# Decode attention in eight score tiles with pages turned two units ahead, its ways in and out rebuilt, and S5's powers moved into the first projection

### What is the reference?

```python
def s5_mixer(u, h0_re, h0_im, ...):
    ar = mag * jnp.cos(li * dt); ai = mag * jnp.sin(li * dt)
    zr = ((ar - 1.0) * lr + ai * li) / den; zi = (ai * lr - (ar - 1.0) * li) / den
    ...   # complex scan h[t] = a h[t-1] + z (B u[t]), then y = C h + d u, gelu, gate

def mla_sample_attn(q_nope, q_rope, ckv, k_rope, past_ckv, past_kr, w_uk, w_uv):
    q_lat = jnp.einsum('nthd,chd->nthc', q_nope, w_uk)            # 16 heads, 256 latents
    s_past = (q_lat . past_ckv + q_rope . past_kr) * MLA_SCALE    # 8192 past positions
    s_new = (q_lat . ckv + q_rope . k_rope) * MLA_SCALE           # the new token
    p = jax.nn.softmax(jnp.concatenate([s_past, s_new], axis=-1), axis=-1)
    o_lat = p[..., :l] . past_ckv + p[..., l:] . ckv
    return jnp.einsum('nthc,chd->nthd', o_lat, w_uv)
```

### What was edited?

In decode attention:

- `scores` runs both halves of the pages together: half 0 in array columns b, half 1 in array columns b+2 (mod 4) of the same rows, into two PSUM banks. Eight tiles are in one round. A unit's chunks are cut into 0 to 3 and 4 to 8, and PE's order becomes scores(w+1; 0 to 3), values(w), scores(w+1; 4 to 8).
- `turned` now counts whole units, so no score of a unit starts before its fourth group is turned. DVE's order becomes maximum(w), turn(w+1; group 3), turn_prob(w), outputs(w-1), turn(w+2; groups 0, 1, 2). `turn_prob` is three instructions, since half 1 lies two partition groups over.
- ACT issues unit w+2's last group and then, after a wait for values(w), the first three groups of unit w+3.
- Way in: the new token's values move behind unit 0's scores and are copied by ACT. Way out: the second search for a maximum and the rescaling go; the sums over groups go under the units, one sequence at a time, and only the last stands behind unit 31.

In S5: the powers and z move to the first projection, behind `evacuate(5)`. `states(0)` no longer waits for `kt`; the step products come behind `states(0)` on PE, in banks 4 to 7, and their masking on DVE behind pass 0. PE's order becomes states(q+1), local(q), carried(q).

```diff
                     evacuate(5)
+                    dve.wait_ge(dt_done, 2)
+                    ...
+                    power(2, 1, 1)
+                    power(3, 2, 1)
+                    power(4, 2, 2)
+                    ...
+                    ch.link(V.reciprocal(den, den))
+                    for out, a, b, op in ((zr, am, ai, ALU.add), (zi, ai, am, ALU.subtract)):
+                        ...
                     scale(0, q_r, 4, 3, 0)
...
                         if q == 0:
                             pe.wait_ge(u_ready, 4)
-                            pe.wait_ge(kt_ev, LC)
+                            pe.wait_ge(bus_ev, 1)
                             pe.wait_ge(wst_ev, 6)
...
                     states(0)
-                    local(0)
-                    for q in range(1, 4):
-                        states(q)
+                    pe.wait_ge(cz_done, 1)
+                    for l in range(LC):
+                        ...
+                        mm.then_inc(kt_done, 1)
+                    for q in range(4):
+                        if q < 3:
+                            states(q + 1)
                         local(q)
-                        carried(q - 1)
-                    carried(3)
+                        carried(q)
...
+                        if q == 0:
+                            V.memset(hh[:, 1, :, :, 0:4], 0.0)
+                            products_of_steps()
...
-                    def scores(w, half):
+                    def scores(w, chunks):
...
+                        for j in chunks:
+                            for half in range(2):
+                                for b in range(4):
+                                    m = MM(bank[quads[(b + 2 * half) % 4], 2 * x + half, 0:256], qc[quads[b], (w // NU) % 2, j, :],
+                                           ckT[quads[b], x, half * UP // 2:(half + 1) * UP // 2, 32 * j:32 * j + 32],
+                                           start=j == 0, stop=j == NJ - 1)
...
-                    scores(0, 0)
+                    scores(0, range(NJ))
+                    own_values()
                     for w in range(WU):
-                        scores(w, 1)
                         if w + 1 < WU:
-                            scores(w + 1, 0)
+                            scores(w + 1, range(4))
                         values(w)
+                        if w + 1 < WU:
+                            scores(w + 1, range(4, NJ))
+                        if w % NU == 1 and w > NU:
+                            blocks(w // NU - 1)
+                    blocks(NS - 1)
...
                         if w >= 1 and w + CKS - 1 < WU:
-                            fetch_act(act, w + CKS - 1)
+                            fetch_act(act, w + CKS - 1, (3,))
+                        if w + CKS < WU:
+                            fetch_act(act, w + CKS, (0, 1, 2))
...
-                            if g % 2:
+                            if g == 3:
                                 m.then_inc(turned, 1)
...
-                        V.transpose(probT[:, w % 2, :], prob[:, w % 2, :]).then_inc(pt_done, 1)
+                        x, low, high = w % 2, slice(0, UP * 16), slice(UP * 16, UP * 32)
+                        V.transpose(probT[:, x, low], prob[:, x, low])
+                        V.transpose(probT[64:128, x, high], prob[0:64, x, high])
+                        V.transpose(probT[0:64, x, high], prob[64:128, x, high]).then_inc(pt_done, 1)
...
+                    turn(1, (0, 1, 2))
                     for w in range(WU):
                         if (w + 1) % NU == 0 and w + 1 < WU:
                             queries((w + 1) // NU)
+                        maximum(w)
                         if w + 1 < WU:
-                            turn(w + 1, (0, 1))
+                            turn(w + 1, (3,))
+                        turn_prob(w)
                         if w:
                             outputs(w - 1)
-                        maximum(w)
-                        if w + 1 < WU:
-                            turn(w + 1, (2,))
-                        turn_prob(w)
-                        if w + 1 < WU:
-                            turn(w + 1, (3,))
+                        if w + 2 < WU:
+                            turn(w + 2, (0, 1, 2))
                     outputs(WU - 1)
```

More of the change, by code:

```diff
@@ L575, in _ @@
                         mm.then_inc(wst_done, 1)
[L577 to L586, removed]
                     def states(q):
@@ L1214, in _, with own_values @@
                                start=False, stop=True)
                     m.then_inc(pe_i, 1)
-                    pe.wait_ge(dve_i, 2)
-                    def scores(w, half):
[L1220 to L1230, removed]
+                    def own_values():
+                        for n in range(NS):
+                            for half in range(2):
+                                m = MM(bank[0:H, 4 + n // 2, (n % 2) * KVL + half * P:(n % 2) * KVL + (half + 1) * P],
+                                       cn[:, half, n, :], ident[:, :], start=True, stop=True)
+                        m.then_inc(own_done, 1)
@@ new lines, in blocks @@
+                    def blocks(n):
+                        pe.wait_ge(o_ev, NU * (n + 1))
+                        for half in range(2):
+                            m = MM(bank[:, 6, (half * NS + n) * H:(half * NS + n + 1) * H],
+                                   o_all[:, n, half * P:(half + 1) * P], sel[:, :], start=True, stop=True)
+                        return m
+                    def scores(w, chunks):
+                        if chunks[0] == 0:
+                            if w % NU == 0:
+                                pe.wait_ge(q_ready, w // NU + 1)
+                            pe.wait_ge(turned, w + 1)
+                            if w >= 2:
+                                pe.wait_ge(p_done, w - 1)
+                        x = w % 2
+                        for j in chunks:
+                            for half in range(2):
+                                for b in range(4):
+                                    m = MM(bank[quads[(b + 2 * half) % 4], 2 * x + half, 0:256], qc[quads[b], (w // NU) % 2, j, :],
+                                           ckT[quads[b], x, half * UP // 2:(half + 1) * UP // 2, 32 * j:32 * j + 32],
+                                           start=j == 0, stop=j == NJ - 1)
+                        if chunks[-1] == NJ - 1:
@@ L1368, in outputs @@
                         V.scalar_tensor_tensor(out=o_all[:, n, :], in0=o_all[:, n, :], scalar=decay[:, k],
-                                               in1=bank[:, 2 + w % 2, 0:KVL], op0=ALU.mult, op1=ALU.add).then_inc(o_ev, 1)
+                                               in1=bank[:, 4 + w % 2, 0:KVL], op0=ALU.mult, op1=ALU.add).then_inc(o_ev, 1)
+                    ch.settle()
+                    dve.wait_ge(q_copied, 1)
                     queries(0)
+                    dve.wait_ge(pe_i, 2)
+                    ch.link(V.tensor_copy(m_all[0:H, :], bank[0:H, 3, 0:NS]))
+                    for b in range(1, 4):
+                        V.tensor_copy(m_all[quads[b], :], m_all[0:32, :])
+                    ch.link(V.memset(l_all[0:H, :], 1.0))
+                    dve.sem_inc(dve_i, 1)
+                    turn(1, (0, 1, 2))
                     for w in range(WU):
@@ L1392, in _ @@
-                    ch.link(V.tensor_copy(top[:, :, :], top8[:, :].unsqueeze(1).broadcast_to((NS, 4, HP))))
+                    nh = lambda ap: ap.rearrange("p (n h) -> p n h", h=H)
+                    ch.link(V.reciprocal(rtot[:, :, :], nh(bank[:, 7, 0:NS * H])))
+                    for c in range(2):
+                        m = V.tensor_tensor(olat[:, c], nh(bank[:, 6, c * NS * H:(c + 1) * NS * H]), rtot[:, :, :], ALU.mult)
+                    ch.link(m)
                     dve.sem_inc(dve_i, 1)
```

151 lines of the change are left out of this document (64 added, 87 removed).

### What does the profiler show before the change?

The page is one execution under the profiler, slowest core; times in us unless marked ns, Lnnn a source line. Parts: engine busy times, 40 slices in busy tenths (PEclk is TensorE's granted clock), DMA queues, the critical chain, the costliest instruction groups (busy, mean ns, idle before and its releaser), DMA issues. The chain is left out here.

```text
span 3226.0 us, 58525 instructions
## 1 busy us (share of the span) xinstructions
PE 3003.9 (93%) x23095; PEld 2627.9 (81%) x23095; DVE 1814.0 (56%) x2745; ACT 600.9 (19%) x1199; POOL 873.6 (27%) x496
## 2 busy tenths in 40 slices
PE   6967999998999889999999999997889999999996
PEld 6844666666555489999999999994589999999996
DVE  8795655565888645643524345667737515434354
ACT  3111444542000012110100001105512100000011
POOL 3300000100000045433434344420045344443432
PEclk9978999998999989999999999998989999999998
DMA  2100000003887521111111111202111111111112
GB/s 101 53 14 31 15 14 0 14 26 117 228 231 226 147 99 55 46 42 55 42 49 46 42 50 39 68 27 87 53 46 55 47 51 46 41 51 40 51 42 71
DMA packets 129158, 206.34 MB, mean 64 GB/s; under 512 B 14834, under 2 KB 95730, under 8 KB 128275
## 3 DMA queue, kind: packets, MB, share of 16 engines
q1 hardware_dynamic: 90994, 162.31, 16.4%
q10 hardware_dynamic: 38016, 41.99, 4.5%
HBM read 189.87 MB, written 6.25 MB: 61 GB/s over the span
## 5 line engine op out<-in xcount | busy, mean ns | idle before, releaser
L121 POOL TENSOR_TENSOR sb_slab_hi<-sb_slab_raw,sb_ones 128x1024 fp32r<-128x1024 f32 (+3 forms) x214 | 345.7, 1615 | 1725.2 <-PE ps_trunk_out L139 1053.0
L137 PE MATMUL ps_trunk_out<-sb_h_hi,sb_slab_hi 128*128 128x344 f32 x2400 | 768.0, 320 | 0.0
L138 PE MATMUL ps_trunk_out<-sb_h_hi,sb_slab_lo 128*128 128x344 f32 x2400 | 764.8, 319 | 0.0
L139 PE MATMUL ps_trunk_out<-sb_h_lo,sb_slab_hi 128*128 128x344 f32 x2400 | 764.4, 319 | 0.0
L123 POOL TENSOR_TENSOR sb_slab_lo<-sb_slab_raw,sb_slab_hi 128x1024 fp32r<-128x1024 f32 (+3 forms) x214 | 488.7, 2283 | 16.8
L138 PEld LDWEIGHTS ps_trunk_out<-sb_h_hi,sb_slab_lo 128*128 128x128 f32 x2400 | 450.4, 188 | 0.6
L137 PEld LDWEIGHTS ps_trunk_out<-sb_h_hi,sb_slab_hi 128*128 128x128 f32 x2400 | 450.4, 188 | 0.6
L139 PEld LDWEIGHTS ps_trunk_out<-sb_h_lo,sb_slab_hi 128*128 128x128 f32 x2400 | 450.4, 188 | 0.0
L137 PE MATMUL ps_trunk_out<-sb_ffn_a_hi,sb_slab_hi 128*128 128x344 f32 x1056 | 336.9, 319 | 4.9 <-DVEq L1529 4.9
L139 PE MATMUL ps_trunk_out<-sb_ffn_a_lo,sb_slab_hi 128*128 128x344 f32 x1056 | 337.9, 320 | 0.0
L138 PE MATMUL ps_trunk_out<-sb_ffn_a_hi,sb_slab_lo 128*128 128x344 f32 x1056 | 336.2, 318 | 0.0
(11 more groups left out here) (394 smaller groups left out, 4531.9 us busy)
## 6 DMA issues: line engine op xcount, KB each, us to landing
sb_slab_raw<-f_w_gu SPq DMA_DIRECT2D x88, 512.0 KB, 3.5
sb_dec_ck<-cache ACTq DMA_DIRECT2D x256, 144.0 KB, 2.8
sb_dec_ck<-cache SPq DMA_DIRECT2D x256, 144.0 KB, 3.1
sb_slab_raw<-f_w_down SPq DMA_DIRECT2D x32, 384.0 KB, 3.1
sb_slab_raw<-f_w_down SPq DMA_DIRECT2D x32, 320.0 KB, 2.9
sb_slab_raw<-e_w_out SPq DMA_DIRECT2D x24, 256.0 KB, 2.6
sb_slab_raw<-o_w_in SPq DMA_DIRECT2D x12, 512.0 KB, 3.5
sb_slab_raw<-e_w_in SPq DMA_DIRECT2D x10, 512.0 KB, 3.5
```

The costliest lines, as they stand in the source:

```text
L121: nc.gpsimd.tensor_tensor(hi, raw, one, ALU.mult).then_inc(self.hi_done[s], 1)
L137: nc.tensor.matmul(out[:, t, 0:TT], a, x_hi(k)[:, cols], start=k == 0, stop=False)
L138: nc.tensor.matmul(out[:, t, 0:TT], b, x_hi(k)[:, cols], start=False, stop=False)
L139: last = nc.tensor.matmul(out[:, t, 0:TT], a, x_lo(k)[:, cols], start=False, stop=k == kc - 1)
```

### How long did it take before?

| | us |
|---|---|
| median of three runs (3225.1 to 3228.49) | 3226.78 |
| the profiled execution's own time | 3227.78 |
| its span, first to last instruction | 3226.0 |
| PE busy in the span | 3003.9 (93%) |
| DVE busy | 1814.0 (56%) |
| ACT busy | 600.9 (19%) |
| S5, from 153 to 282 | about 129 |
| decode attention, from 749 to 1137 | about 388 |

### What was expected?

In the units a cycle of values, half the scores, maximum, one turn and probabilities was taken to bound the kernel, in S5 DVE. -11.2 - 6.8 + 45.2 - 9.8 = +17.4 on 3227.8 gave 3245, median 3244; range 3184 to 3274.

### What happened to the run time?

The kernel needs nearly the same time, 0.44% more.

The changed kernel takes **3240.02 us** (median of 6 runs, 3237.26 to 3244.57), the kernel before 3226.36 (6 runs, 3224.39 to 3228.49). The ratio is 1.0044, with a 95% interval of 1.0031 to 1.0057: 0.44% slower. The profiled execution took 3239.95 us with a span of 3238.1, the forecast for it was 3245.

What follows compares the result with a forecast made beforehand.

Steps and rivals of the forecast that it cites:

- The step at the full clock: Decode attention units: stop 4.0, four chunks 1.86, values 1.86, five chunks 2.32 make 10.04 us, against 10.48 before.
- The stop of 4.0: Units: PE waits each unit for maximum (2.37), turn (1.37) and about 0.25 hand-over; 0.58 before.
- A round of eight: Scores in the units: eight tiles taken as 0.232 us, between 0.221 (cost as four) and 0.442 (as two rounds).
- the prediction's estimate by that rule: Scores: weight loads wait for both streams, about 0.34 a round, 3240 to 3300; within the not-abreast rival, chance 0.07.
- The clock: Units: granted clock falls behind each stop, losing 1.9 us a step (1.3 to 2.75); step 11.94, +45.2 over 31.
- The pages: Units: ACT's six page issues take 4.8 us and end with the next bias; cost nothing. Late-pages rival: 3260, chance 0.03.
- The way in: Start of decode attention: scores start earlier, unit 0's 18 rounds end at 779.9 against 786.72, -6.8 us.
- The way out: Behind unit 31's maximum: 0.3 more for probabilities, last output add to reciprocal 2.0 instead of 12.1; -9.8 us.
- S5: Pass 0 starts at 184.9 instead of 199.48, masking (3.3) returns behind it; -11.2 us net, pass 2 not late.
- The powers under the projection: First projection: 35 small instructions (5.5 us) behind evacuate(5) cost nothing; without cover, 1.
- the forecast's own range: Whole kernel: 3222 to 3272 us, with clock loss 1.3 to 2.75 and one-off gains right by 4.
- a clock that holds: Rival in the units: full clock stays, step 10.04, whole kernel 3185 us; chance 0.18.

### Why was the prediction right?

The forecast was 3244 and slower; 3240 was measured. Term by term:

- **The step at the full clock** was 10.04 by the sum; the first two steps took 10.06 and 10.05, and 10.11 with the clock held. The stop of 4.0 is 3.9. A round of eight, taken as 0.232 from the values, is 0.215 where it repeats and 0.24 with the line's ends shared out (1.96/8, 2.39/10). The choice between 0.221 and 0.442 was right. By the Trainium skill ("TensorE: Matmul & The Clock Gate", Part 3, "The mechanism") a weight load overlaps matmuls in flight only where its row group differs; the prediction's estimate by that rule was 0.34 a round. The trace differs from it: with two tiles in each row group a round took 0.215.
- **The clock** was taken at 1.9 a step, the mean of three losses in the kernel before, two in S5 and one behind unit 31. Once the clock has fallen, the steps are 12.46 and 11.43, 2.4 and 1.4 above 10.05: 1.9 on the mean, and both inside the ends of 1.3 and 2.75. That a loss follows such a stop was read from rows and is the mechanism; that the mean of three losses of other lines hits the mean of two unlike steps so closely is luck. The sum was 3 us too high, since the first two steps lose nothing and the step is 11.84 over all 31. The second of them also limits the reading that no stop of this length is followed by the full clock: behind the stop of 3.91 ahead of 781.28 the clock read 1.00. That the clock sets the size, and not the stop alone, is shown by the two kernels with added work.
- **The pages** cost nothing in the changed kernel: the page's row of line 1336 has 2.5 us of waiting for DMA in all, and both waits that make it up, 1.43 and 1.09, stand ahead of the units. ACT's six issues took 4.0, less than the 4.8 allowed.
- **The way in** was -6.8 and is -6.8. Scores ran in 6.51 where 6.7 was reckoned.
- **The way out** was -9.8 and is -9.4. The piece from the outputs to the reciprocal is 1.75 in place of 2.0. From the maximum to the last output add it became 1.0 longer, not 0.3: the last values took 3.64 behind a stop of 4.72, before 3.30 behind 4.04.
- **S5**: pass 0 at 184.9 against 185.53, of which 0.58 is a later start of the stage; the masking behind it costs 3.1 (pass 0 to pass 1 is 21.68 in place of 18.58) against 3.3. Net -11.5 against -11.2, from the end of the projection on. PE was not late for pass 2, which starts 18.58 behind pass 1.
- **The powers under the projection** were costed at nothing. They take 8.35 there (104.78 to 113.13), not 5.5, and the projection ends 0.58 later, at 152.25 against 151.67. That is not theirs: `evacuate(5)`, ahead of them, already starts 0.57 later (103.63 against 103.06). From there to the end it is 48.6 in both kernels. The first row is of the changed kernel, the second of the kernel before:

```profile
103.63 1.23 DVE L411 TENSOR_TENSOR sb_z<-ps_w_in_out,sb_rstd 128x1032 f32<-128x1032 f32 x1 [1.30 <-PE ps_w_in_out L139]
...
103.06 1.23 DVE L411 TENSOR_TENSOR sb_z<-ps_w_in_out,sb_rstd 128x1032 f32<-128x1032 f32 x1 [0.73 <-PE ps_w_in_out L139]
```

- **What no term named** is -1.5 between the GLU and the decode attention and -1.4 behind it. The first goes with the move of the powers: the stretch is 465.2 to 465.6 in the eight traces that have it, and 467.1 to 468.4 in the three that don't. What links them is open. The second is no more than the scatter of the traces, in which that stretch is 2086.9 to 2092.5.
- **One sum is off**: with a loss of 2.75 and one-off gains that fall 4 short, the upper end of the forecast's own range is 3275, not 3272. The range that was given reaches to 3274, and nothing else rests on it.

The rivals: a clock that holds would have given 3185. The kernel with added work is that case, and takes 3188. So its price was right, and its condition was not met in the changed kernel.

### What carries over to other kernels?

When a faster engine's work leaves a wait in its place, price the wait twice: as time, and as what the engine does slower behind it. Here eight tiles took 3.6 us of scores out of each unit, the longer stop gave 3.3 back, and the clock behind it 1.8 more. Before work is sped up, look whether its followers can start any sooner: with the pages turned a whole unit earlier the regular stop of 3.9 went, and the kernel came out 40 us under the one before, with page loads and DVE's own list setting the pace.

### What did the runs show of the hardware?

- The granted clock can fall and rise once in every step of a loop and settle in a rhythm of two steps (12.46, 11.43), each losing a different share of its scores and values.
- A stop of 3.91 was followed by a clock of 1.00 the first time and of 0.50 the second.
- Matmuls whose result nobody reads, 14 in each unit, made the kernel 52 us faster; 7 made it 48 faster.
- With stops of 1.6 to 2.2 in each step but the first, 29 steps of 31 ran at the full clock's length and two did not; with stops of 0.4 to 3.7 ahead of the scores, and second ones in some units, the clock was 0.88 from 770 to 1070.
- One more round of eight 32x32 tiles, two in each row group, cost 0.215, one more round of four 0.218. Where two sets of four tiles follow one another, the second starts beside the last rounds of the first.
